# A two-layer decoder trunk on one core: one uniform sequence of expert groups, row adds inside the last item, and a host-transposed input

**Profiler page.** How to read it: one execution, slowest core, us unless ns; L and a number is a source line. 1 busy time by engine, 2 the same in 40 slices (tenths; PEclk the granted TensorE clock), 3 DMA queues, 4 the chain that set the end, 5 groups by cost and what they waited for, 6 DMA issues and landing times.

```text
span 1607.0 us, 21031 instructions
## 1 busy us (share of the span) xinstructions
PE 1565.7 (97%) x7295; PEld 1294.4 (81%) x7295; DVE 1233.3 (77%) x1167; ACT 1062.8 (66%) x1109; POOL 88.0 (5%) x93
## 2 busy tenths in 40 slices
PE   8999999999999998999999999999999999999996
PEld 6888888888888877887887887887887887887884
DVE  5664765444665587988888888888888888888886
ACT  5566553444557646777777777777777777777774
POOL 0000000000000005920000000000000000002000
PEclk9999999999999999999999999999999999999998
DMA  9753455454543354999999999999999999999991
GB/s 367 243 180 131 157 208 184 183 184 182 184 183 132 123 186 158 374 404 394 374 386 355 374 385 356 372 388 357 386 392 357 373 391 357 373 384 366 415 370 74
DMA packets 74202, 471.68 MB, mean 294 GB/s; under 512 B 9088, under 2 KB 14976, under 8 KB 19248
## 3 DMA queue, kind: packets, MB, share of 16 engines
q1 hardware_dynamic: 71648, 462.01, 75.5%
q0 software_dynamic: 2512, 9.12, 1.4%
HBM read 458.52 MB, written 12.58 MB: 293 GB/s over the span
## 4 chain that ended last, share of the span: by engine, by line
PE 92%; DVE 3%; ACT 2%; issue 2%; DMA 0%; DVEq 0%; SPq 0%; ACTq 0%
PE bank L502 29%; PE bank L504 28%; PE bank L503 28%; PE bank L711 2%; ACT w_hi L896 1%; PE bank L582 1%; PE bank L604 1%; PE bank L532 1%; PE bank L592 1%; DVE w_lo L1220 1%; DVE gates L1325 0%; PE bank L552 0%; PE bank L566 0%; DVE xg_lo L1529 0%; DVE xs L1333 0%
## 5 line engine op out<-in xcount | busy, mean ns | idle before, releaser
L1220 DVE TENSOR_TENSOR w_lo<-raw_ring,w_hi 128x2048 fp32r<-128x2048 f32 x429 | 982.8, 2293 | 225.2 <-ACT w_hi L896 210.2
L896 ACT CAST w_hi<-raw_ring 128x2048 fp32r<-128x2048 f32 x429 | 820.6, 1913 | 133.9 <-PE bank L504 131.1
L502 PE MATMUL bank<-w_hi,xg_hi 128*128 128x512 f32 x896 | 360.7, 403 | 1.3 <-DVE xg_lo L1529 1.3
L504 PE MATMUL bank<-w_hi,xg_lo 128*128 128x512 f32 x896 | 351.0, 392 | 0.0
L503 PE MATMUL bank<-w_lo,xg_hi 128*128 128x512 f32 x896 | 349.2, 390 | 0.0
L502 PE MATMUL bank<-w_hi,t_hi 128*128 128x512 f32 x656 | 263.6, 402 | 3.3 <-DVE t_lo L1248 1.9
L503 PE MATMUL bank<-w_lo,t_hi 128*128 128x512 f32 x656 | 256.0, 390 | 0.0
L504 PE MATMUL bank<-w_hi,t_lo 128*128 128x512 f32 x656 | 256.0, 390 | 0.0
L502 PE MATMUL bank<-w_hi,aT_hi 128*128 128x512 f32 x536 | 210.9, 394 | 13.0 <-DVE aT_lo L1406 13.0
L503 PE MATMUL bank<-w_lo,aT_hi 128*128 128x512 f32 x536 | 209.7, 391 | 0.0
L504 PE MATMUL bank<-w_hi,aT_lo 128*128 128x512 f32 x536 | 209.6, 391 | 0.0
(11 more groups left out here) (190 smaller groups left out, 894.4 us busy)
## 6 DMA issues: line engine op xcount, KB each, us to landing
raw_ring<-in_w_moe SPq DMA_DIRECT2D x336, 1024.0 KB, 6.0
raw_ring<-in_w_dense SPq DMA_DIRECT2D x93, 1024.0 KB, 4.8
h_rows<-kT SPq DMA_DIRECT2D x22, 256.0 KB, 5.8
gates<-h_rows SPq DMA_DIRECT2D x7, 512.0 KB, 5.7
y_rows<-gates POOLq DMA_DIRECT2D x7, 512.0 KB, 6.5
xs<-in_x SPq DMA_DIRECT2D x2, 512.0 KB, 6.0
out<-work SPq DMA_DIRECT2D x4, 256.0 KB, 2.5
qT<-in_gain_ffn POOLq DMA_DIRECT2D x1, 512.0 KB, 5.6
```

What stands on the lines that cost most here:

```text
L502: pe.matmul(to, l_hi, r_hi, start=first, stop=False)
L504: return pe.matmul(to, l_lo, r_hi, start=False, stop=last)
L896: act.copy(w_hi[:, u % SPLIT, :], raw_ring[:, u % RAW, :]).then_inc(s_hi, 1)
L1220: dve.tensor_tensor(w_lo[:, s, :], raw_ring[:, u % RAW, :], w_hi[:, s, :].bitcast(F32), ALU.subtract).then_inc(s_lo, 1)
```

**Timings so far.**

| | us |
|---|---|
| median of 3 runs | 1613.17 |
| the three runs | 1608.96, 1613.17, 1613.25 |
| the profiled execution: its time | 1608.87 |
| the profiled execution: span of the trace | 1607.0 |
| TensorE busy in the span | 1565.7 |
| VectorE busy | 1233.3 |
| ScalarE busy | 1062.8 |

**Task.**

```
per layer:  h = rms_norm(x) * gain
            q, k, v of three attention branches and three gates = h @ w_in     (1024 -> 5632 columns)
            each branch attends, is projected to 1024 columns and multiplied by sigmoid(gate)
            x = x + (sum of branches) @ w_out
            h = rms_norm(x) * gain
layer 0:    x = x + (silu(h @ w_gate) * (h @ w_up)) @ w_down                   (2816 hidden columns)
layer 1:    route each token to its best 2 of 8 experts (softmax of the two logits);
            x = x + sum of w_e * (silu(h @ w_gate[e]) * (h @ w_up[e])) @ w_down[e]   (3584 hidden columns)
at the end: rms_norm(x) * norm_final
```

**Change tried.**

1. Input: the host passes `x` transposed as well (`x_T`). The tile `xT` lies where `gates` is later. SyncE loads it in two halves and units 0 and 1 in four tiles of 256 KB each, ahead of all else; `x` itself comes after unit 2, `ident` after unit 3. ScalarE and VectorE round and split `xT` and the tiles piece by piece, and TensorE waits piece by piece in the first two units. The 16 transposes of the first stream are gone. TensorE makes 18 unread products instead of 12, on a zeroed piece of `w_lo`, before any data is there. A first small activation loads ScalarE's table.
2. Items 0 to 6: positions 41 and 42 of the unit sequence of an item are now the two gate/up units of the next item's first group, and position 43 is the last down unit. `turn_rows` stands one down earlier, between gate/up unit B of the item's last group and the down before the last. `next_group` then has the steady order of a group: A, `act_transpose`, B, down. ScalarE and VectorE use `turn` throughout: rounding and splitting the gathered rows stands behind the silu (`times_up`) of the last group, and `keep_output` between the second and third cast of the turn of the next item's first group. TensorE waits for it ahead of the first down of the next item. SyncE issues the units in this order, with `load_rows` two units later.
3. Item 7: each of the four row adds stands behind a pair of groups (pairs 2, 3, 4 and 5 of 5) on VectorE; the number of items is read ahead of item 7 on TensorE, ScalarE and VectorE; ScalarE starts to round the first half of the output when the first half of the last down is done (`s_half`).
4. Final norm: `times_gain` of the second half of the tokens stands between the variance and the reciprocal, and one of the four output DMAs is issued by ScalarE.

`unread`, `s_clear`, `s_tile...`, `s_warm`, `s_half` are its new semaphores and tiles. The diff, cut to its core:

```diff
-WARM_START, WARM_HALF, WARM_CHOICE, WARM_RANK = 12, 6, 14, 5
+WARM_START, WARM_HALF, WARM_CHOICE, WARM_RANK = 18, 6, 14, 5
...
+            def load_xT(half):
+                to = slice(half * KT // 2, (half + 1) * KT // 2)
+                sp.dma_start(xT[:, to, :], x_T[:, to, :]).then_inc(s_xT[half], 16)
+
+            def fill_tiles(u):
+
+                for k in range(4):
+                    a = slice(k * COL, (k + 1) * COL)
+                    sp.dma_start(raw_ring[:, u, a], w_dense[u][:, a]).then_inc(s_tile[3 * u + k] if k < 3 else s_raw[u], 16)
+
             sp.dma_start(gain_col[:], gains_T).then_inc(s_gain0, 16)
+            load_xT(0)
+            fill_tiles(0)
+            load_xT(1)
+            fill_tiles(1)
...
-            for u in range(MOE_U0):
+            for u in range(2, MOE_U0):
+                if u == 3:
+                    load_x(0)
+                    load_x(1)
                 if u == 4:
+                    sp.dma_start(ident[:], c_ident).then_inc(s_ident, 16)
...
+
+                with sp.Fori(0, ITEM_UNITS // RAW - 1) as turn:
+                    for q in range(first, first + RAW):
+                        fill(MOE_U0 + q, turn * RAW + moe_unit(i, q - RAW + 1), w_moe[i, turn * RAW + q])
+
+            for at in range(2):
+                step(0, at, 0, at)
+            with sp.Fori(0, SENT) as i:
+                turns_from(i, 2)
+                load_rows(i + 1)
+                for at in range(TAIL, TAIL + 3):
+                    step(i, at, i, at)
+                for at in range(2):
+                    step(i, ITEM_UNITS - 1 + at, i + 1, at)
+                step(i, ITEM_UNITS + 1, i, ITEM_UNITS - 1)
+            turns_from(SENT, 2)
+            for at in range(TAIL, ITEM_UNITS):
+                step(SENT, at, SENT, at)
             sp.wait_ge(s_meta, 1)
...
-                pe.wait_ge(s_lo, u + 1)
+                if u > 1:
+                    pe.wait_ge(s_lo, u + 1)
                 for t, to in enumerate(banks):
                     for k in range(4):
+                        if u < 2 and t == 0:
+                            if k % 2 == 0:
+                                pe.wait_ge(s_trl, 2 * u + k // 2 + 1)
+                            pe.wait_ge(*((s_tile_lo, 3 * u + k + 1) if k < 3 else (s_lo, u + 1)))
...
-                pe.wait_ge(s_trl, 16 * l + 2)
-                if l == 0:
-                    keep_warm(WARM_START, bank[7], t_hi[:, 0:2, :].rearrange("p k t -> p (k t)"))
+                if l:
+                    pe.wait_ge(s_trl, 16 * l + 2)
+                else:
+                    pe.wait_ge(s_clear, 2)
+                    keep_warm(WARM_START, bank[7], w_lo[:, SPLIT - 1, 0:COL]).then_inc(s_warm, 1)
                 for j in range(2 * IN_CG):
...
-                group(MOE_U0 + 2, moe_unit(i, 2), 1, 1, acc1, xg_hi, xg_lo, ff0(i) + 1, 1, True)
+            def middle(i, sent=False, kept=None):
+
+                gate_up(MOE_U0 + 2, 0, 1, 1, xg_hi, xg_lo, moe_unit(i, 3))
+                act_transpose(0, 1, ff0(i) + 1)
+                gate_up(MOE_U0 + 3, 1, 1, 1, xg_hi, xg_lo, moe_unit(i, 4))
+                if kept is not None:
+                    pe.wait_ge(s_yrow, kept)
+                down(MOE_U0 + 4, 0, 1, acc1, ff0(i) + 1, moe_unit(i, 5), True, False)
...
+                g = EXPERT_G - 2
+                group(MOE_U0 + TAIL - 3, moe_unit(i, TAIL - 3), 0, 1, acc1, xg_hi, xg_lo, ff0(i) + g, 1, False)
+                gate_up(MOE_U0 + TAIL, 0, 1, 1, xg_hi, xg_lo, moe_unit(i, TAIL + 1))
+                act_transpose(0, 1, ff0(i) + (g + 1))
+                gate_up(MOE_U0 + TAIL + 1, 1, 1, 1, xg_hi, xg_lo, moe_unit(i, TAIL + 2))
+                if sent:
+                    turn_rows(i + 1)
+                down(MOE_U0 + TAIL + 2, 0, 1, acc1, ff0(i) + (g + 1), moe_unit(i, TAIL + 3), False, False)
+
+            def next_group(i):
+
+                u = ITEM_UNITS - 1
+                pe.wait_ge(s_gal, i * 2 + 3)
+                gate_up(MOE_U0 + u, 0, 0, 1, xg_hi, xg_lo, moe_unit(i, u + 1))
+                pe.wait_ge(s_gal, i * 2 + 4)
+                act_transpose(1, 1, ff0(i + 1))
+                gate_up(MOE_U0 + u + 1, 1, 0, 1, xg_hi, xg_lo, moe_unit(i, u + 2))
+                down(MOE_U0 + u + 2, 1, 1, acc1, ff0(i + 1), moe_unit(i, u + 3), False, True)
 
             def last_down(i):
-                down(MOE_U0 + ITEM_UNITS - 1, 1, 1, acc1, ff0(i + 1), moe_unit(i, ITEM_UNITS), False, True)
+
+                act_transpose(1, 1, ff0(i + 1))
+                down(MOE_U0 + ITEM_UNITS - 1, 1, 1, acc1, ff0(i + 1), moe_unit(i, ITEM_UNITS), False, True, halves=s_half)
...
-                middle(i, sent=True)
-                act_transpose(1, 1, ff0(i + 1))
-                turn_rows(i + 1)
-                last_down(i)
-                first_group(i + 1, ITEM_UNITS)
-                pe.wait_ge(s_yrow, i * 2 + 2)
-            middle(N_EXP - 1)
-            act_transpose(1, 1, ff0(N_EXP))
-            last_down(N_EXP - 1)
-            combine(N_EXP - 1)
+                middle(i, sent=True, kept=i * 2 + 2)
+                next_group(i)
             pe.wait_ge(s_meta, 1)
             items = pe.value_load(meta[0:1, 0:1], min_val=N_EXP, max_val=ITEMS)
+            middle(SENT, kept=2 * SENT + 2)
+            last_down(SENT)
+            combine(SENT)
...
+
+            def round_tile(u, k):
+
+                act.wait_ge(s_tile[3 * u + k] if k < 3 else s_raw[u], 16)
+                a = slice(k * COL, (k + 1) * COL)
...
+            def turn(split_at, k, par, tbs, uval, done, last=False, down_too=True, rows=None, kept=None):
 
                 if k:
                     round_act(1 - par, tbs, done)
                 split_at(3)
                 silu(par, tbs, uval + 2)
+                if rows is not None:
+                    round_gathered(rows)
                 if not last:
                     split_at(4)
+                    if kept is not None:
+                        keep_output(kept)
                     if k and down_too:
                         split_at(5)
...
-                turn(lambda j: split_at(i, TAIL + j), 1, 1, 1, moe_unit(i, TAIL), ff0(i) + (EXPERT_G - 1), last=True)
+                turn(lambda j: split_at(i, TAIL + j), 1, 1, 1, moe_unit(i, TAIL), ff0(i) + (EXPERT_G - 1), last=not sent,
+                     rows=i + 1 if sent else None)
...
-                act.wait_ge(s_used, moe_unit(i, ITEM_UNITS))
+                act.wait_ge(s_used, moe_unit(i, ITEM_UNITS + 2))
...
-                act.wait_ge(s_used, moe_unit(i, ITEM_UNITS))
                 for ch in range(2):
+                    act.wait_ge(*((s_used, moe_unit(i, ITEM_UNITS)) if ch else (s_half, i + 1)))
                     act.activation(y_hi[:, ch * COL:(ch + 1) * COL], bank[2 + ch][:], ACT.Copy,
                                    scale=slot_w[:]).then_inc(s_yh, 1)
...
-                split_at(i, ITEM_UNITS)
-                round_act(1, 1, ff0(i + 1))
-                split_at(i, ITEM_UNITS + 1)
-                round_gathered(i + 1)
-                keep_output(i)
-                split_at(i, ITEM_UNITS + 2)
-                turn(lambda j: split_at(i, ITEM_UNITS + j), 0, 0, 1, moe_unit(i, ITEM_UNITS), ff0(i + 1))
-            middle(N_EXP - 1)
-            round_act(1, 1, ff0(N_EXP))
-            round_output(N_EXP - 1)
+                u = ITEM_UNITS - 1
+                turn(lambda j: split_at(i, u + j), 1, 0, 1, moe_unit(i, u), ff0(i + 1), kept=i)
             act.wait_ge(s_meta, 1)
             items = act.value_load(meta[0:1, 0:1], min_val=N_EXP, max_val=ITEMS)
+            middle(SENT)
+            round_act(1, 1, ff0(N_EXP))
+            round_output(SENT)
...
+                act.wait_ge(s_xg, 4 + t + 1)
                 act.activation(h_tok[:, t, 0:COL], h_tok[:, t, 0:COL], ACT.Copy, scale=rstd[:, t:t + 1]).then_inc(s_y[0], 1)
+            act.wait_ge(s_y[0], 2)
+            act.dma_start(out[0, P:2 * P, 0:COL], h_tok[:, 1, 0:COL]).then_inc(s_out, 16)
...
+                if meanwhile is not None:
+                    meanwhile()
                 dve.wait_ge(s_std, n + 1)
                 dve.reciprocal(rstd[:], std[:]).then_inc(s_rstd, 1)
...
+                pairs = EXPERT_G // 2 - 2
+                starts = [0, pairs] if not fetched else [0] + list(range(pairs - 2 * TB + 1, pairs + 1))
+                for n, (a, b) in enumerate(zip(starts, starts[1:])):
+                    with dve.Fori(a, b) as pair:
+                        for q in range(2):
+                            v = 5 + 3 * q
+                            turn(lambda j: split_at(i, v + j, pair), 1, q, 1, pair * 2 + (ff0(i) + (2 + q)))
+                    if fetched:
+                        add_row(n // TB, n % TB)
...
+            def add_row(c, t):
+
+                if c == 0 and t == 0:
+                    dve.wait_ge(s_back, 16 * 2 * TB)
+                last = dve.scalar_tensor_tensor(out=xs[:, t, :], in0=r_row[2 * c + t], scalar=r_back_w[:, c, t:t + 1],
```

(46 more changed lines are left out.)

129 lines of the change are left out of this document (62 added, 67 removed).

**Forecast.** TensorE bounds the kernel, busy 1565.7 of 1607.0 us. Terms -5.4 - 10.5 + 2.0 - 7.6 = -21.5 take the profiled 1608.87 to 1587.4; half the gap between run levels makes 1589.5, range 1582 to 1600.

**Effect.** Change in run time: -1.2%.

| | before | after |
|---|---|---|
| median, us | 1611.14 (4 runs, 1608.96 to 1613.25) | 1591.98 (4 runs, 1591.18 to 1592.64) |
| ratio after/before, 95% interval | | 0.988 [0.9864, 0.9897] |
| the profiled execution: its time | 1608.87 | 1592.64 |
| the profiled execution: span | 1607.0 | 1590.7 |

The account below looks back on a forecast made before the run.

Parts of the forecast that it names:

- Start, -5.4: Start of the kernel: without transposes and with weights in tiles, unit 3 starts at 26.1 instead of 31.5 us.
- From there ... so nothing gives it back: After unit 3: ScalarE and VectorE have one cast and one split per 5.4 us, so the gain at the start stays.
- The level of the runs: Whole kernel: runs before lay at two levels 4.3 us apart; half of that was added, 1587.4 becoming 1589.5.
- Boundaries, -10.5: Between items 0 to 6: both stalls go, one of 0.3 for `keep_output` comes; net 1.5 us per item, seven times.
- Row adds, +2.0: Item 7: each of four adds ahead of `split_act` stalls TensorE by about 0.4 to 0.5 us.
- Tail, -7.6: End of the kernel: an earlier last down at full clock, earlier adds, a shorter norm and output issue; ends -8.5 and -5.
- steps (a) and (b): Last down: starts at 1585.5 instead of 1589.09 (-3.6), and no longer runs at the low clock (-2.2).
- (c) to (e): Behind the last down: earlier split and adds -0.85; item count read earlier -0.3, `times_gain` moved -0.25; three output transfers -0.45.
- VectorE is not the bound at the boundaries: Rival at item boundaries: VectorE takes back 0.8 to 1 us more each and adds cost 5.1, giving 1600; chance 0.12.
- The start did gain: Rival at the start: small tiles land later, or TensorE runs at 1.2 GHz in unit 0, giving 1595; chance 0.08.
- No gather was late: Rival in item 7: late gathers hold the first add and all splits behind it, about 1592; chance 0.01.
- Gains and payments did not cancel: Rival for the whole kernel: VectorE bound, no gain at the start and a tail at its lower end, 1608; chance 0.04.

Follow-up runs that it names:

- Experiment 3: Kernel before the change, with 25 instead of 14 unread products while the experts are chosen: 1607.55 us, ratio to the kernel before 0.9979.
- experiment 7: Changed kernel with `keep_output` behind the third cast of its turn instead of between the second and third: 1589.23 us, ratio to the kernel before 0.9857.
- Experiment 5: Changed kernel with the four row adds back at the end of item 7, all else changed: 1595.44 us, ratio to the kernel before 0.9899.

**Why the prediction was right, and where it was not.**

The time (1589.5 forecast, 1592.0 measured) and the four mechanisms of the sum hold, but the sum missed one term of 4.8 us, and that the time came so near is in part luck. On the profiled executions it was 1587.4 against 1592.64.

- *Start, -5.4.* Measured -5.8 up to the selection, and 5.6 with the clock made even. The tiles landed in time for a first product at 8.69; the 18 products took 6.7 us from 1.45, not 5.6 from about 2, and still ended ahead of the data. Unit 3 was cast at 21.0, forecast 21.8, and TensorE started it at 25.7, forecast 26.1; the stall of 0.6 at unit 2 did not come. The prediction's ten transfers issued within the first 5 us are eight by 5.6 us in the trace of before; that they overlap holds.
- *"From there ... so nothing gives it back"* is the step that failed. It looked for what could take the gain back in the casts and splits of the dense stage only. In the stage that chooses experts TensorE stands still for 2.5 us, in both kernels, and its clock then falls for 4 us in one execution and for 13 in another: -5.8 became -1.0. The clock had been used for the tail and not looked up in the other place where TensorE waits long, though the trace of before showed it there.
- *The level of the runs.* The forecast took half of the 4.3 us between the two levels of before, without a cause. Experiment 3 points to that clock as the cause: 2.1 us were added for something that made 4.8 in the profiled pair. The two errors, 5.2 in the sum and 2.1 added for the level, partly cancel, which is the luck in the distance of 2.5 us of the medians.
- *Boundaries, -10.5.* -10.2 in the ledger. The period of 119.24 (forecast 119.2), no wait for `aT_lo` in the outer loop and the stall for `keep_output` came as described. The first group of item 7 took 9.44 instead of 8.74: the forecast had its stall at 0.3, as in the other items, and left out the two small operations of item 7 (0.60) that stand ahead of `split_act` there. No run has the new order of the boundaries alone; that it is the cause rests on the period, on the waits that are gone and on experiment 7.
- *Row adds, +2.0.* +2.4. The place and the number of the stalls were right; one costs 0.5 to 0.75 and not 0.4 to 0.5, since the products behind a stall also step more slowly.
- *Tail, -7.6.* -7.5; the last down starts 1.29 behind the last transposes (forecast 1.4) and runs at full clock. Experiment 5 confirms steps (a) and (b), 5.8 us; (c) to (e) were not tested one by one.
- *The rivals.* VectorE is not the bound at the boundaries: the period says so. The start did gain; TensorE at 1.2 GHz in unit 0, which that rival named, shows with whole units and not with tiles. No gather was late, and TensorE did not wait for `raw_ring`. Gains and payments did not cancel.

**What to carry to other kernels.**

Wherever TensorE waits for some us, look up the granted clock of the stretches behind the wait, at every such place and not only at the end: a wait that stays the same can cost differently, and two levels in the runs of one kernel may be this clock. What the mean granted clock of each run tells is worth reading before a difference of a few us is explained by anything else. When work is spread into a tight pipeline, its price is set by what stands right behind it: four whole adds ahead of `split_act` cost 2.4 us, the same sums in eight halves behind it 0.2 at most.

**What the runs showed that was not expected.**

- The same wait of 2.5 us in the same stage is followed by 4 us at 1.2 GHz in one kernel's profiled execution and by 13 us in the other's, and runs of one kernel differ by 4 to 6 us, in step with their mean granted clock. What decides the length of the slow stretch was not settled; between the wait and item 0 both kernels issue the same products. In the seven profiled executions with 14 unread products, one of each kernel, that stretch takes 7.50, 7.50, 9.01, 9.27, 9.41, 9.76 and 10.84 us, in the five with 25 it takes 5.89 to 5.91.
- Eleven more unread products, all at a place where TensorE waited, take 5.3 us off the changed kernel and 5.6 off the upper level of the one before.
- A recorded idle time of TensorE understates a stall: 0.25 us of it came with 0.53 us of lost time in a group with an add, and a down that started 0.25 us late with 0.38 us per item.
- A wait that the profile names "issue" can be one for another engine: the 0.47 us at the first down of item 7 end 0.1 us behind `split_act`, and go when `keep_output` stands later.
